# Running sums of a Mamba-2 scan: sixteen rows made once, spread to each head by one product with a column of the identity

### What is the reference?

```python
def segsum_exp(a_cs):                      # exp(a_cs[l] - a_cs[s]) for s <= l, else 0
    ...
def ssd_chunked(x, dt, A, B, C):
    xdt = x * dt[..., None]
    a = dt * A                             # (tokens, 16 heads)
    a_cs = jnp.cumsum(a, axis=-1)          # running sums along the tokens
    decay_in = segsum_exp(a_cs)
    cb = jnp.einsum("bclgn,bcsgn->bcgls", Cc, Bc)
    y_diag = jnp.einsum("bcgls,bcgjls,bcsgjp->bclgjp", cb, decay_in, xdt)
    ...                                    # states carried between chunks
```

### Which lines change?

The running sums are also made once as 16 rows (head on the partition, 256 tokens on the free axis), by two products in `cumulative` into the free half of PSUM bank 6. ScalarE copies them into SBUF with one more copy ahead of the drain of block 3, over the first 16 partitions of a cosine table that only the first block reads. In the scan stage `sums` becomes one product that contracts over 16 partitions: column h of the identity, broadcast to 128 columns, with the 16 rows.

```diff
+        acs_rows = C('cos_mla')[0:S_HEADS]
@@ mix_pe, cumulative
                 M.matmul(o[:, 16:32], C('upto', 2, T)[:, 1, P:T], av[:, 1], start=False, stop=True)
+                M.matmul(second(6)[0:S_HEADS], av[:, 0], C('upto', 2, T)[:, 0], start=True, stop=False)
+                M.matmul(second(6)[0:S_HEADS, P:T], av[:, 1], C('upto', 2, T)[:, 1, P:T], start=False, stop=True)
@@ mix_act
                 drain_block(n % 2, chunk4(n), [(ACT.Copy, acs[:], ps[:, 4, T:T + 32].rearrange("p (a b) -> p a b", a=2)),
+                                               (ACT.Copy, acs_rows, ps[0:S_HEADS, 6, T:2 * T]),
                                                (ACT.Exp, lamv[:, 2:4], ps[:, 5, T:T + 2])] if n == 3 else ())
@@ ssd_pe
             def sums(h):
                 if h >= 4:
                     p.wait_ge(N['diff'].sem, N['diff'].due(p))
-                for sg in range(2):
-                    mm = M.matmul(ps[:, h % 4, 0:T], av[:, sg, h:h + 1].to_broadcast([P, P]), C('upto', 2, T)[:, sg],
-                                  start=(sg == 0), stop=(sg == 1))
-                mm.then_inc(N['bc_mm'].sem, N['bc_mm'].up(p))
+                M.matmul(ps[:, h % 4, 0:T], C('ident')[0:S_HEADS, h:h + 1].to_broadcast([S_HEADS, P]), acs_rows,
+                         start=True, stop=True).then_inc(N['bc_mm'].sem, N['bc_mm'].up(p))
```

### What does the profiler show before the change?

One profiled execution on the slowest core, in us unless ns is written; L12 is line 12 of the kernel. 1 busy time (PEld: TensorE's weight loads), 2 busy tenths in 40 slices (PEclk: granted clock), 3 DMA queues, 4 the chain that ended last, 5 costly groups with the idle time before them and its releaser, 6 DMA issues.

```text
span 3660.6 us, 54879 instructions
## 1 busy us (share of the span) xinstructions
PE 3471.2 (95%) x23714; PEld 2909.1 (79%) x23714; DVE 1958.6 (54%) x2742; ACT 550.7 (15%) x1032; POOL 161.0 (4%) x166
## 2 busy tenths in 40 slices
PE   6999999997889999999899999999899999999989
PEld 2445475545778879998799999999799978889968
DVE  2266852225657736541666666644465673275662
ACT  1000011123334321000100000000101121101130
POOL 0000002000000010000000000000050000050000
PEclk8999999998979989999999999999999999999999
DMA  8888623102322244454344444455234423344413
GB/s 340 323 330 327 258 104 124 58 12 72 101 65 76 58 175 167 169 177 150 124 166 170 166 167 172 173 184 184 104 138 151 160 81 127 115 150 150 162 57 128
DMA packets 134752, 559.44 MB, mean 153 GB/s; under 512 B 57504, under 2 KB 61856, under 8 KB 72112
## 3 DMA queue, kind: packets, MB, share of 16 engines
q1 hardware_dynamic: 120256, 456.17, 35.6%
q10 hardware_dynamic: 14304, 100.42, 6.9%
HBM read 539.24 MB, written 17.30 MB: 152 GB/s over the span
## 4 chain that ended last, share of the span: by engine, by line
PE 68%; DVE 4%; ACT 2%; SPq 1%; DMA 1%; issue 1%; DVEq 0%; ACTq 0%
PE ps L2578 14%; PE ps L465 13%; PE ps L2975 10%; PE ps L2634 7%; PE ps L2152 7%; PE ps L3510 5%; PE ps L1592 2%; PE ps L1595 1%; PE ps L3381 1%; PE ps L1690 1%; PE ps L3496 1%; SPq L1413 1%; PE ps L3087 0%; DMA pack_t<-arena 0%; PE ps L1635 0%
## 5 line engine op out<-in xcount | busy, mean ns | idle before, releaser
L465 PE MATMUL ps<-arena,ring 128*128 128x256 f32 (+3 forms) x3200 | 842.0, 426 | 33.9 <-DVEq L2787 11.6
L465 PEld LDWEIGHTS ps<-arena,ring 128*128 128x128 f32 (+1 forms) x3200 | 610.9, 191 | 263.9 <-issue 182.4
L2578 PE MATMUL ps<-arena 128*128 128x128 f32 x2560 | 292.4, 275 | 0.0
L2578 PEld LDWEIGHTS ps<-arena 128*128 128x128 f32 x2560 | 289.1, 192 | 0.0
L2578 PE MATMUL ps<-arena,ring 128*128 128x128 f32 x1920 | 220.9, 275 | 0.0
L2578 PEld LDWEIGHTS ps<-arena,ring 128*128 128x128 f32 x1920 | 217.7, 192 | 0.1
L2975 PE MATMUL ps<-arena 128*128 128x128 f32 x1792 | 204.7, 275 | 0.0
L2975 PEld LDWEIGHTS ps<-arena 128*128 128x128 f32 x1792 | 202.4, 192 | 0.0
L796 DVE SCALAR_TENSOR_TENSOR arena<-arena,small 128x512 f32<-128x512 f32 x240 | 180.4, 752 | 35.8 <-DMA arena<-in_ada_late 19.3
L3510 PE MATMUL ps<-arena,ring 128*128 128x256 f32 x832 | 180.2, 379 | 0.0
L3510 PEld LDWEIGHTS ps<-arena,ring 128*128 128x128 f32 x832 | 157.9, 190 | 22.2 <-issue 1.0
(11 more groups left out here) (502 smaller groups left out, 4515.0 us busy)
## 6 DMA issues: line engine op xcount, KB each, us to landing
ring<-in_weights SPq DMA_DIRECT2D x402, 1024.0 KB, 4.8
arena<-in_ada_late ACTq DMA_DIRECT2D x64, 1024.0 KB, 8.1
arena<-in_gates SPq DMA_DIRECT2D x56, 256.0 KB, 3.5
arena<-in_front ACTq DMA_DIRECT2D x8, 1024.0 KB, 9.1
arena<-in_x ACTq DMA_DIRECT2D x2, 2048.0 KB, 12.5
keep_g<-arena SPq DMA_DIRECT2D x14, 256.0 KB, 2.0
arena<-keep_h SPq DMA_DIRECT2D x3, 1024.0 KB, 7.5
arena<-in_ctx ACTq DMA_DIRECT2D x1, 2048.0 KB, 23.9
```

The source lines that it names most:

```text
L465: mm = M.matmul(o, ring[:, slot, k, c0:c0 + w], rhs, start=(kc == 0), stop=(kc == ktiles * WK - 1))
L2578: mm = M.matmul(o, w[:, k], x(k), start=(k == 0), stop=(k == HD - 1))
```

### What were the times without the change?

| what | before |
|---|---|
| time, median of 3 runs | 3660.08 us (3659.43 to 3662.98) |
| profiled execution: its own time / its span | 3662.34 us / 3660.6 us |
| TensorE matmul busy | 3471.2 us, 95% of the span |
| VectorE busy | 1958.6 us, 54% |
| ScalarE busy | 550.7 us, 15% |
| granted TensorE clock, whole span / scan stage of the first layer (2967.7 to 2999.0 us) | 0.965 / 1.00 |
| share of the chain of waits on line 3381 (`sums`) | 1% of the span |
| DMA share in that scan stage | 0.00 |

### Faster or slower?

The edit cost 0.51% of the run time.

| | before | after |
|---|---|---|
| time, median | 3660.08 us (9 runs, 3653.76 to 3664.12) | 3677.36 us (9 runs, 3671.26 to 3689.03) |
| ratio to before, 95% interval | | 1.0051 (1.0041 to 1.0062) |
| profiled execution: span | 3660.6 us | 3676.3 us |
| granted TensorE clock, whole span | 0.965 | 0.954 |
| scan stage, first sums to the multiply behind the scan, first / second later layer | 31.16 / 31.14 us | 40.64 / 40.6 us |

The kernel became slower by half a per cent. The scan stage is counted from the start of the first `sums` record to the start of the VectorE multiply that follows the last `weigh` (line 3446 before, 3448 after), a head from the start of its sums to that of the next. The stage took 9.5 us more in each layer, 18.9 us in all.

What follows compares the result with a forecast made beforehand. TensorE was taken to bound the scan at 1.85 us a head, then VectorE or a ring through both engines at 1.50; 2 x (5.4 - 0.75) = 9.3 us gained gives 3650.8 us, 8 times in 10 between 3648.3 and 3653.8.

Steps and rivals of the forecast that it cites:

- TensorE bounds the scan, and one product in place of two halves the sums: Scan stage: TensorE sets the pace at 1.85 us a head; one product cuts a head's sums from 1.06 to 0.53 us.
- The rival that the 16-row product would cost as much as both old ones: Scan sums: the new product saves nothing, so only the 1.5 us loss is left; no separate chance given.
- VectorE, or a ring through both engines, then bounds at about 1.50 us a head: Scan after the change: VectorE needs 1.47 us, weigh-output-sums-diff ring 1.52; 1.50 taken, 0.35 less over some 14 heads, 4.9 us.
- TensorE then needs 1.32 us a head, so it no longer bounds: Scan stage: with the sums halved, TensorE's 1.32 us a head falls below VectorE's 1.47 us.
- The strongest way to a slower kernel: Scan: TensorE, waiting in every head, loses full clock; 2.64 us a head, end near 3682 us; slower given 0.04.
- The first sums come 0.53 us earlier: Opening of each layer's scan: the first head's sums finish 0.53 us sooner, with nothing to hide it.
- The added products cost 0.75 us a layer and the copy nothing: Projection, where TensorE bounds: two added products cost 0.53 and 0.22 us; the copy falls to idle ScalarE, free.
- Behind the scan all moved with it: Work behind the scan hangs on VectorE's last weigh and should move up whole.
- the saving that the prediction worked out: Whole kernel: two layers, each gaining about 5.4 us in the scan less 0.75 for added products, 9.3 us gained.

### Why was the prediction wrong?

The main cause of the measured outcome is TensorE's clock. In the changed kernel it fell from 1.00 to 0.50 as the scan opened and stayed there until the scan's end, in both layers, so that a head took 2.62 us in place of 1.86 and the stage 40.6 us in place of 31.1. Two stages give 18.9 us; the ratio of 1.0051 on 3660.08 us is 18.7 us.

The prediction went in steps. Point by point:

- **TensorE bounds the scan, and one product in place of two halves the sums.** TensorE did bound before. The halving was too much: in a kernel whose heads 0 to 7 used one product over 128 rows and heads 8 to 15 the new one over 16, the second half ran at 1.00 with a sum of 0.64 us against 1.06 before, where the prediction had 0.53. The rival that the 16-row product would cost as much as both old ones fails at full clock, but at half clock it took 1.15 us.
- **VectorE, or a ring through both engines, then bounds at about 1.50 us a head.** Nearly right at full clock: 1.56 us in that second half, and it is the ring. VectorE's weigh, the output products, the next sums and the diff follow one another in the chain of waits.
- **TensorE then needs 1.32 us a head, so it no longer bounds.** This is the step that failed. It priced the new products at the clock that the rows of before show, 1.00, and took it for granted behind the change. At 0.50 TensorE needs 2.62 us a head and bounds the scan more than ever. The 1.32 us was also too low for 1.00: in the second half named above, every other head's output began 1.50 us behind the one before it with TensorE busy throughout (2983.58 and 2985.08 us).
- **The strongest way to a slower kernel: the full clock is lost, 2.64 us a head, near 3682 us.** This is what happened, at nearly that price, 2.62 us and 3677.36 us, but it was given only 4 chances in 100. The reason given, that TensorE would now wait in every head, does not hold: with one product over 128 rows a head has the same waits, and 18 us of that loop ran at 1.00.
- **The first sums come 0.53 us earlier.** 0.44 us: 0.71 us from their start in place of 1.15.
- **The added products cost 0.75 us a layer and the copy nothing.** The products cost 0.84 us where they stand. The copy's cost does not show: from the multiply behind the first scan to the first sums of the second, a stretch that holds the second layer's products and copy, it was 492.4 us before and 492.3 us after. Behind the scan all moved with it: from the multiply behind the scan of the second layer to the end it was 138.1 us before and 137.8 us after.

Two things work together, and the runs take them apart.

The fall comes in the opening. TensorE idles 1.88 us, makes the sums of three heads, and in most of the kernels idles again. Where these sums were two 128-row products a head, as before the change, the clock fell in one of four profiled openings (two layers each of two kernels); with one product a head, over 16 or over 128 rows, in all eight; with two 16-row products a head, in both of two. These counts suggest that the change made the fall likelier; they do not show by what. In eight of the eleven falls the clock went down 0.6 to 1.2 us behind the start of the burst, while TensorE worked without a gap, so neither the end of the burst nor the second idle stretch can be the cause there; one of the eight is the fall behind two 128-row products a head, after just the work of the kernel before. Only three falls, all with one 128-row product a head, came behind the second idle stretch. That chance decides an opening is not ruled out. By itself the fall costs little: with one product over 128 rows for every head the clock came back after 3 to 7 us and the kernel took 3655.46 us, 0.998 of before (0.997 to 0.999).

What makes it costly is the 16 rows. Once the clock is at half, a loop whose sums contract over 16 partitions does not bring it back: in none of six stretches of over 17 us, against seven of seven in which 128-row sums ran. With that product made twice a head, to the column count of before, it stayed at 0.50 for 49 us and the kernel took 3705.28 us. With heads 0 to 7 over 16 rows and heads 8 to 15 over 128, it came back to 1.00 in the second half, in both layers. But 16 rows do not pull down a clock that is full: with the first four heads summed in the old way, twelve heads of 16-row sums ran at 1.00, and the kernel took 3653.72 us, 0.9988 of before (0.9979 to 0.9998). Much of the saving that the prediction worked out is there when the clock holds: by the medians 4.5 us with the first four heads summed in the old way and 7.8 us with one 128-row product for every head, where the prediction had 9.3 with 1.50 us a head and no loss in the opening.

The Trainium skill ("TensorE: Matmul & The Clock Gate", Part 1) says that the gate is set by how busy the engine has been and that activity releases the throttle. For the 128-row loop the trace agrees. For the 16-row loop it does not: there TensorE was busy 33.82 of 34.00 us at 0.50, by the profile's own count of busy.

Open: what brings the clock down in the opening; why the same 16-row loop holds a full clock and doesn't win one back; where between 16 and 128 rows this turns; whether it is the rows or the data that stream through the other 112 of them; whether the output products, which fill 64 columns of the array, have a share in it; and how often the opening of the kernel before loses its clock. None of these was tried.

### What carries over to other kernels?

Before work is taken off TensorE, price it at both levels of its clock, above all where the profile shows an idle stretch just ahead: the rows of before show the clock only for the work of before. Here a product over 16 partitions cost as much at a given clock as one over 128 (1.22 us each in the records at half clock, 1.56 us a head with either at full clock), so where the rest of an operand is at hand and meets zeros, contract over all 128 rows. After such a change read the granted clock of the stage first; a stage that is busy all the time can be busy at half speed, as this one was for 33.82 of 34.00 us.

### What did the runs show of the hardware that was not expected?

- Busy time in the records and the granted clock part company. In 16-row loops TensorE was busy 33.82 of 34.00 us and 48.75 of 49.00 us, at 0.50 throughout.
- What the loop does to the clock depends on the clock that it finds. Eight to twelve heads of the same 16-row loop ran at 1.00 where the clock was full when they began (13 us in one kernel, 17 us in another); where it was at half, it stayed there.
- A stationary operand that is nearly all zeros did no harm: the 128-row product has one row that isn't zero, and 18 us of its loop ran at 1.00.
- The clock can fall while TensorE is at work: in the changed kernel it went from 0.99 to 0.50 in the middle of the first burst of sums, at 2966 us, 1.1 us after a gap of 1.88 us. Eight of eleven profiled falls came so.
